# State space stage: the product with silu(z) on VectorE behind the skip term, instead of on GpSimd

## The diff under test

The multiplication of tt by silu(z) is taken out of GpSimd's list and put into VectorE's, right behind the two skip terms of the same block. It has the same operands and counts up the same semaphore s_gz. VectorE waits for the last evacuation of the group's z (s_pev), and for its own skip terms (s_stt).

```diff
                     for k in range(2):
                         e.scalar_tensor_tensor(out=tt[k][:], in0=xsT[g % 2][k][:, 260 + b * 512:772 + b * 512], scalar=vecs[:, V_D + 2 * g + k:V_D + 2 * g + k + 1],
                                                in1=bank(k), op0=ALU.mult, op1=ALU.add).then_inc(s_stt, 1)
+                    e.wait_ge(s_pev, N_PP[g, "z", 7])
+                    for k in range(2):
+                        e.wait_ge(s_stt, 8 * g + 2 * b + k + 1)
+                        e.tensor_tensor(out=tt[k][:], in0=tt[k][:], in1=szT[:, k, b * 512:(b + 1) * 512], op=ALU.mult).then_inc(s_gz, 1)
...
-                def gate(g, b):
-                    for k in range(2):
-                        e.wait_ge(s_stt, 8 * g + 2 * b + k + 1)
-                        e.wait_ge(s_pev, N_PP[g, "z", 7])
-                        e.tensor_tensor(out=tt[k][:], in0=tt[k][:], in1=szT[:, k, b * 512:(b + 1) * 512], op=ALU.mult).then_inc(s_gz, 1)
-
...
                 for g in range(8):
-                    if g >= 1:
-                        gate(g - 1, 3)
                     for u in range(4, 17):
                         scaled(g, u)
-                    for b in range(3):
-                        gate(g, b)
                     if g < 7:
                         for u in range(4):
                             scaled(g + 1, u)
-                gate(7, 3)
                 end_phase(e, 4)
```

## What the kernel has to compute

```python
def merge_branches(y_ret, g_ret, y_ssd, x_ssd, z, gates, p):
    ...
    ys = y_ssd + p['ssd_D'].reshape(SSD_GROUPS, SSD_HPG)[:, :, None] * x_ssd
    ys = (ys.reshape(b, L, SSD_INNER) * jax.nn.silu(z)).reshape(b, L, SSD_GROUPS, SSD_NORM_GROUP)
    ys = (ys * lax.rsqrt(jnp.mean(ys * ys, axis=-1, keepdims=True) + EPS)).reshape(b, L, SSD_INNER)
    o_ssd = (ys * p['ssd_norm_w']) @ p['w_ssd_o']
    ...
```

## Where the time went without the edit

| what | value |
|---|---|
| time, median of 3 runs | 2470.58 us (2462.03 to 2559.95) |
| profiled execution | 2463.54 us, its slowest core's span 2461.6 us |
| VectorE busy | 1333.2 us (54%) |
| GpSimd busy | 738.3 us (30%) |
| ScalarE busy | 1137.5 us (46%) |
| TensorE busy | 1907.6 us (77%) |
| the gate on GpSimd (L1544) | 64 products, 128.2 us |
| the taps on VectorE (L1305) | 128, 349.8 us |

### Profiler output for the unedited kernel

The page is one execution under the profiler, slowest core; times in us unless marked ns, Lnnn a source line. Parts: engine busy times, 40 slices in busy tenths (PEclk is TensorE's granted clock), DMA queues, the critical chain, the costliest instruction groups (busy, mean ns, idle before and its releaser), DMA issues.

```text
span 2461.6 us, 36621 instructions; the slowest of 8 cores (2447.9 to 2461.6 us)
## 1 busy us (share of the span) xinstructions
PE 1907.6 (77%) x11308; PEld 965.7 (39%) x11308; DVE 1333.2 (54%) x1549; ACT 1137.5 (46%) x1744; POOL 738.3 (30%) x811
## 2 busy tenths in 40 slices
PE   4588698798798567777778686877777658999996
PEld 1247356365365223333333333332333223444442
DVE  2232533524524457787878788787878640111126
ACT  4245635644544545555656556465556431111222
POOL 0030430430420305142332516160523323224424
PEclk9799999899899878788778788787788658999999
DMA  9220120210200331222313132222223047256316
GB/s 291 71 62 18 48 73 18 80 58 1 86 18 1 117 85 49 54 75 54 79 43 85 41 76 61 63 74 59 74 55 78 25 108 221 77 147 171 93 59 215
DMA packets 329586, 194.91 MB, mean 79 GB/s; under 512 B 142902, under 2 KB 316854, under 8 KB 329335
## 3 DMA queue, kind: packets, MB, share of 16 engines
q1 hardware_dynamic: 329400, 192.58, 27.9%
HBM read 165.53 MB, written 27.01 MB: 78 GB/s over the span
## 4 chain that ended last, share of the span: by engine, by line
PE 55%; DVE 13%; ACT 12%; issue 10%; DMA 4%; SPq 2%; POOL 2%; DVEq 1%; ACTq 1%; POOLq 0%
PE ps_all L1403 11%; PE ps_all L618 9%; PE ps_all L1764 8%; PE ps_all L1761 4%; PE ps_all L1454 4%; PE ps_all L1456 4%; PE ps_all L615 3%; DVE acc L1305 2%; DVE S L1318 2%; DVE S L1322 2%; PE ps_all L645 2%; ACT Dec L1217 2%; PE ps_all L195 1%; PE ps_all L1776 1%; PE ps_all L1415 1%
## 5 line engine op out<-in xcount | busy, mean ns | idle before, releaser
L1403 PE MATMUL ps_all<-hT,wbfS 128*128 128x512 bf16 (+1 forms) x1728 | 440.2, 406 | 18.6 <-ACT wbfS L1147 12.9
L1305 DVE SCALAR_TENSOR_TENSOR acc<-raw,vecs_s,acc 128x2308 f32<-128x2308 f32 (+1 forms) x128 | 349.8, 2733 | 5.1
L1544 POOL TENSOR_TENSOR tt<-tt,szT 128x512 f32<-128x512 f32 x64 | 128.2, 2024 | 623.0 <-DVE tt L1348 623.0
L1555 POOL TENSOR_TENSOR xw<-xs_tm,wall 128x256 bf16<-128x256 bf16 x272 | 254.5, 970 | 113.9 <-ACT xs_tm L1190 77.3
L1403 PEld LDWEIGHTS ps_all<-hT,wbfS 128*128 128x128 bf16 x1728 | 173.4, 106 | 229.6 <-issue 103.9
L618 PE MATMUL ps_all<-wbfR,hT 128*128 128x256 bf16 x2176 | 251.9, 277 | 8.6 <-DVE rt L563 8.6
L1764 PE MATMUL ps_all<-yb,wA 128*128 128x512 bf16 x1024 | 232.0, 380 | 0.0
L618 PEld LDWEIGHTS ps_all<-wbfR,hT 128*128 128x128 bf16 x2176 | 214.7, 99 | 42.3 <-issue 10.8
L1454 PE MATMUL ps_all<-negm_s,identb_s 128*128 128x512 bf16 x256 | 122.2, 477 | 121.5 <-ACT Dec L1217 71.6
L1217 ACT ACTIVATE Dec<-ps_all 128x1024 f32<-128x1024 f32 x128 | 130.9, 1023 | 172.9 <-PE ps_all L1456 144.6
L1331 DVE TENSOR_TENSOR Ms<-ps_all,Dec 128x1024 bf16<-128x1024 f32 x128 | 155.6, 1216 | 94.5 <-ACT Dec L1217 51.9
(11 more groups left out here) (173 smaller groups left out, 3102.8 us busy)
## 6 DMA issues: line engine op xcount, KB each, us to landing
Eb<-ec_scr SPq DMA_DIRECT2D x256, 128.0 KB, 6.4
wstR<-w_in SPq DMA_DIRECT2D x24, 1024.0 KB, 5.7
wstS<-w_in SPq DMA_DIRECT2D x48, 512.0 KB, 7.2
xt<-x SPq DMA_DIRECT2D x16, 512.0 KB, 13.9
wm<-w_mod SPq DMA_DIRECT2D x4, 2048.0 KB, 19.6
yrT_scr<-yT SPq DMA_DIRECT2D x32, 256.0 KB, 2.3
ysT_scr<-yo SPq DMA_DIRECT2D x64, 128.0 KB, 5.0
wstF<-w_ret_o SPq DMA_DIRECT2D x16, 512.0 KB, 4.4
```

What stands on the lines that cost most here:

```text
L1305: e.scalar_tensor_tensor(out=acc[:, lo:], in0=src, scalar=wk, in1=acc[:, lo:], op0=ALU.mult, op1=ALU.add).then_inc(s_tap, 1)
L1403: ins = e.matmul(bank(6 + (n - 1) % 2)[:, 0:cnt], lhsT=w[:, kc, :], rhs=hT[:, kc, t0:t0 + cnt], start=(kc == 0), stop=(kc == 7))
L1544: e.tensor_tensor(out=tt[k][:], in0=tt[k][:], in1=szT[:, k, b * 512:(b + 1) * 512], op=ALU.mult).then_inc(s_gz, 1)
L1555: ins = e.tensor_tensor(out=xw[:, n % 4, d, :].rearrange("p (h q) -> p h q", h=4), in0=xs_tm[g % 2][:, t, :].rearrange("p (h q) -> p h q", ...
```

## On the chip

Run time went up by 1.4%.

| | before | after |
|---|---|---|
| time, undisturbed runs | 2462 to 2471 us | 2497.14, 2499.34 and 2501.02 us |
| ratio to before | | 1.0139, 95% interval 1.0104 to 1.0173 |
| span of the slowest core | 2461.6 us (core 1) | 2499.2 us (core 7) |
| mean granted clock of the cores | 0.862 to 0.868 | 0.850 to 0.857 |
| VectorE busy | 1333.2 us | 1348.1 us |

In some runs of either kernel (2582 and 2601 us after, 2560 before) one die or both were throttled as a whole, and the undisturbed runs, which alone enter the ratio, are the others. The kernel became slower by 1.4%, some 34 us, where 2475 us (+10) and at most 2494 had been predicted.

A forecast was written before the change was run, and what follows sets the result against it. VectorE's in-order queue was taken as close to the limit in the output loop; 14 us landing in seven groups less some 4 us at the end gave +10 on 2462 to 2471, so 2475 us, between 2458 and 2494.

The forecast's parts named there:

- VectorE's bill: VectorE's queue in the output loop: 64 products, 44 us of work, 1.37 us per pair, 0.59 returned from contention, net 0.78.
- the sum of what lands: Per group, 2.5 of four pairs land at 0.78 us: 2 us in each of 7 groups, 14 us.
- half covered: The pair in the first half of the output loop: about half of its net 0.78 us was to land.
- The gain at the end: Last group, without taps: the shorter way from skip term to square (1.4 us for 4.6) gives back some 4 us.
- The pair at the head of the state phase: The pair at the head of the next group's state phase: covered by ScalarE's and TensorE's own waits, so nothing lands.
- The strongest way to a slower end: No contention returned, nothing covered, every stretch hanging on VectorE: all 44 us land, 2512 us; slower had chance 0.03.

## Review

### Why the prediction was wrong

- **The cause of the loss.** The kernel became 1.4% slower (about 34 us), above all because the two products of the first block of each group stand ahead of a convolution tap, a pass of VectorE for which ScalarE's silu waits. The tap ends 0.6 us later, and TensorE, whose next work hangs on it by way of ScalarE, stands still later and 0.6 us longer and then runs for longer at 1.2 GHz: 36.2 us of each output loop instead of 27.8. One projection of eight matmuls took 3.48 us where it had taken 1.90. With these two products moved behind the tap, and all else as in the kernel after, the kernel took 1.0030 of the kernel before. With extra matmuls put into TensorE's stalls, the kernels with the product on GpSimd and on VectorE took the same time (both 0.9933 of the kernel before; by the mean over the cores 8 us apart instead of 33): the loss needs the stalls and the lower clock behind them.
- **VectorE's bill was nearly right.** It had been put at 44 us of products, of which 0.59 us per pair comes back because the tap no longer shares the time with GpSimd, so a net 0.78 us per pair. Measured were 41.1 us; the tap fell from 3.20 to 2.62 us; since two products start 0.60 us apart, the net delay of a block is 0.6 us, and VectorE's busy time rose by only 15 us. With the product left out on both engines the kernel took 0.9898 of the kernel before, so GpSimd's product had been paid for too. The Trainium skill, "GPSIMD Engine Reference", section 8 (Key points), says that GpSimd shares its SBUF interfaces with VectorE and contends with VectorE's instructions that run in a 2-port mode or read two SBUF operands; the trace agrees, 3.20 against 2.62 us for the tap (two SBUF operands), while the mask, which reads one operand from PSUM, took 1.22 us with and without. A tap that reads a single SBUF operand was slowed as well (1.86 against 1.28 us); no run here shows whether that is the mode which the page means.
- **The step that failed** is the sum of what lands. VectorE does four pairs of products in a group; 2.5 of them were to land at 0.78 us each, 2 us for each of seven groups and 14 us in all, as if a delay on VectorE could cost at most its own length. The queue term measured 1.8 us, nearly as put. But in a group three waits of VectorE for TensorE grew by 2.67 us, which had been put at nothing without a reason, and the state phase by 0.84, where nothing was to land; 0.4 us came back. 4.94 us x 7 = 35 us, not 14.
- **What had been read past.** The profile before showed a granted clock of 0.77 and 0.82 in the output loop, and this was taken as a fixed property of the stretch that leaves VectorE room. It is an outcome of TensorE's stalls, and those hang on VectorE. With the stalls filled, the clock of the stretch behind the first block of the kernel after rose from 0.76 to 0.93. The first block, in the first half of the loop, had been called half covered and is the dearest: the stretch behind it grew by 2.1 us on average (2.55 in the group shown, 1.9 behind the next block), and moving only its products behind the tap, the mask and the carry brought the ratio from 1.0139 to 1.0030.
- **The gain at the end** did not come. 4 us had been put down for the last group, for the shorter way from the skip term to the square. From its first mask to its last normed tile that group took 65.7 us in both kernels (mean of eight cores): neither a gain nor a cost of the products shows there.
- **The pair at the head of the state phase** had been called covered by waits of ScalarE and TensorE. Its 1.2 us did come back, but by another way: in the two passes of the convolution behind it, which no longer run beside GpSimd's product (1.86 to 1.28 us the first, 3.05 to 2.35 the second). So that call was luck, and the state phase as a whole still grew by 0.84 us.
- **The strongest way to a slower end**, 44 us that land whole with nothing returned (2512 us), came nearer to the measured time than the forecast, but for another reason: the contention did return, and the loss depends on place and clock, not on the number of products.
- **Open.** Why the clock comes back so much later after a stall that is only 0.6 us later and longer was not isolated. Nor was it tested whether moving the pair of another block would have helped as much: only the first block's pair was moved. That a core can fall into a slower rhythm (139.9 us per group) or stay out of it with the same program was seen in one execution of the kernel with the first pair moved, where two cores took 2448.4 and 2483.8 us. The part of the loss that is clock is, by two estimates, about three quarters: on four cores where both filled kernels have the same 18.4 us of a loop at 1.2 GHz, 1.2 of 4.5 us stay; and at 0.4 us for each microsecond at 1.2 GHz, as between the groups of one program, the 8.4 us more of a loop make 3.4 of 4.7 us.

### What to carry to other kernels

Before moving work onto a busy in-order engine, look at which instruction stands right behind the new one and who waits for that: here the same two products cost much ahead of the convolution tap that ScalarE waits for, and little behind it. Where TensorE's granted clock in a loop is well under 1, a delay of 0.6 us on another engine can cost a multiple of itself, so count the waits for TensorE at the lower clock as part of the price. Work taken off GpSimd does return time to VectorE (0.59 us per tap here), but that time is worth only what its place in the queue is worth.

### What the runs showed of the hardware

- Added work made both kernels faster: 26 further matmuls in each of seven groups took the kernel before to 0.9933 of its time, and its output loop from 27.8 to 18.2 us at 1.2 GHz; in the kernel after it was 36.2 and became 18.8. The stretch of the kernel after whose stalls were filled was granted 0.93 for 0.76. The Trainium skill, "TensorE: Matmul & The Clock Gate", Part 1, says that the throttled state is the default and that activity releases it; the runs agree.
- GpSimd's product of 128x512 took 1.16 us alone, and up to 3.48 beside a tap; VectorE pays as well, but less (3.20 for 2.62 us). The rows look like turns: the product that started at 1298.57, during the tap, ended 1.0 us behind the tap's end, near the time that it takes alone.
- One program can run on two cores of a chip, in one execution, at 0.868 and 0.855 of the clock and 35 us apart. Its groups took about 133.2, 136.3 or 139.9 us, with 22.0, 28.2 and 38.4 us of their loops at 1.2 GHz.
